# Pooling's input projection moved into the state-space stage of a decoder layer on 8 cores, its sums into the first merge round

### What does this kernel compute?

```python
def _pool_branch(u, w_pool, pool_scale, w_pool_out):   # trailing-window mean minus token
    uf = u.astype(f32)
    cs = jnp.pad(jnp.cumsum(uf, axis=1), ((0, 0), (1, 0), (0, 0)))
    for gi, w in enumerate((2, 4, 8, 16)):             # 256 channels each
        ...
        pooled = (hi - lo) / count - uf[..., lo_c:hi_c]
        outs.append(jnp.einsum('bsc,cd->bsd', pooled, w_pool[gi].astype(f32)))
    y = jnp.concatenate(outs, axis=-1) * pool_scale.astype(f32)
    return y.astype(u.dtype) @ w_pool_out

def _hybrid_mixer(h, ...):
    proj = h @ w_in                                    # 2048 -> 1024 + 1024 + 2048 + 2048
    u_ssm, u_pool, g_a, g_b = ...
    y_a = _s5_branch(u_ssm, ...)                       # z = gelu(scan output); (z @ w_val) * sigmoid(z @ w_gate)
    y_b = _pool_branch(u_pool, w_pool, pool_scale, w_pool_out)
    merged = jax.nn.sigmoid(g_a) * y_a + jax.nn.sigmoid(g_b) * y_b
    return merged @ w_out

# the layer
sh1, sc1, g1, sh2, sc2, g2 = split(silu(c) @ w_ada + b_ada)
h = layernorm(x) * (1 + sc1) + sh1
x = layernorm(ALPHA * x + g1 * hybrid_mixer(h), ln1_g, ln1_b)
h = layernorm(x) * (1 + sc2) + sh2
x = layernorm(ALPHA * x + g2 * (square(relu(h @ w_ff1)) @ w_ff2), ln2_g, ln2_b)
```

### What was edited?

- Pooling's projection (ut, uq of chunk b8 - 1) is issued on TensorE inside group b8 of the state-space stage. ScalarE evicts it into one of three small tiles, and SyncE stores these in DRAM (`up_d`, 16 stores of 128 x 520 f32). After the stage SyncE loads the eight chunks back, two buffers in turn.
- The window sums run on VectorE in the first merge round, one chunk after every second value product (0 to 3) and after every second "ga" product (4 to 7). The "pw" products stand between "ga" and "po" of that round. `w_pool` has a place of its own.
- The own tokens' transposed tile HT is laid out token tile by token tile. Its second half, while not yet written, is a sixth weight buffer for four of the six `w_ada` loads; they are consumed at up 3, up 6, uo 1 and uo 3, the other two at y 1 and y 2.
- The order in which weights rotate through the three buffers is shifted accordingly.

```diff
+COLUMNS_AT = {("up", 3): 0, ("up", 6): 1, ("uo", 1): 2, ("uo", 3): 3, ("y", 1): 4, ("y", 2): 5}
...
+    p.hold(7, "adas")
...
-    p.hold(7, "adas")
...
+        if b:
+            p.claim("ut", b - 1)
+            p.claim("uq", b - 1, 0)
+            p.claim("uq", b - 1, 1)
+    p.claim("ut", 7)
+    p.claim("uq", 7, 0)
+    p.claim("uq", 7, 1)
...
+        if mb == 0:
+            for k8 in range(8):
+                for half in range(2):
+                    p.claim("pw", k8, half)
...
-    order += [(name, n % 2) for n, name in enumerate(S5_ADA + [("wq", 0), ("wq", 1)])]
-    order += [(("glu", 0), 2), (("wpool",), 0)]
+    order += [(name, 5) for name in S5_ADA[:4]]
+    order += [(("wq", 0), 0), (S5_ADA[4], 1), (S5_ADA[5], 1), (("wq", 1), 1)]
...
-    order += [(name, (1, 0, 2)[n % 3]) for n, name in enumerate(ring[1:])]
-    order += [(("wo", 0), 0), (("wo", 1), 2), (("wo", 2), 1), (("wo", 3), 3)]
-    order += [((kind, 0, k), k % 2) for kind in ("f1", "f2") for k in range(4)]
+    order += [(name, (0, 2, 1)[n % 3]) for n, name in enumerate(ring)]
+    order += [(("wo", 0), 1), (("wo", 1), 0), (("wo", 2), 2), (("wo", 3), 3)]
+    order += [((kind, 0, k), (1, 0)[k % 2]) for kind in ("f1", "f2") for k in range(4)]
...
-    got, reach, holder = {}, [0] * 5, [None] * 5
+    got, reach, holder = {}, [0] * 6, [None] * 6
...
+    up_d = nc.dram_tensor("up", [128, 8, 1040], F32, kind="Internal").ap()
...
             return bank[b].bitcast(BF16)[:]
 
 
-        wb = [at_kb(o * KB, 16 * KB, BF16).rearrange("p (a b) -> p a b", a=16) for o in (0, 16, 168, 32, 128)]
...
+        hpT = [HTf[:, 2048 * i:2048 * (i + 1)].rearrange("p (a b) -> p a b", a=16) for i in range(2)]
...
-        xs = [carve(BIG, (30 + 2 * i) * KB, 2 * KB, BF16).rearrange("p (r g c) -> p r g c", r=2, g=4) for i in range(2)]
+        xs = [carve(BIG, 28928 + 2048 * i, 2 * KB, BF16).rearrange("p (r g c) -> p r g c", r=2, g=4) for i in range(2)]
         zt = [at_kb((192 + 2 * i) * KB, 2 * KB, BF16).rearrange("p (j q g2 h) -> p j q g2 h", j=8, q=4, g2=2) for i in range(2)]
         zT = carve(BIG, 0, 16 * KB, BF16).rearrange("p (b n) -> p b n", b=8)
 
-        upT = carve(BIG, 40 * KB, 33280, F32).rearrange("p (k j c) -> p k j c", k=8, j=8)
-        pA = carve(BIG, 73 * KB, 4160, F32).rearrange("p (j c) -> p j c", j=8)
-        pB = carve(BIG, 78 * KB, 4160, F32).rearrange("p (j c) -> p j c", j=8)
-        rct = carve(BIG, 83 * KB, 4096, F32).rearrange("p (j c) -> p j c", j=8)
-        pooledT = carve(RB, 0, 16 * KB, BF16).rearrange("p (k n) -> p k n", k=8)
+        upst = [carve(BIG, 33024 + 2080 * i, 2080, F32).rearrange("p (j c) -> p j c", j=4) for i in range(3)]
+        upT = [carve(BIG, 48 * KB + 4160 * i, 4160, F32).rearrange("p (j c) -> p j c", j=8) for i in range(2)]
+        pA = carve(BIG, 57 * KB, 4160, F32).rearrange("p (j c) -> p j c", j=8)
+        pB = carve(BIG, 62 * KB, 4160, F32).rearrange("p (j c) -> p j c", j=8)
+        rct = [carve(BIG, (67 + 4 * i) * KB, 4096, F32).rearrange("p (j c) -> p j c", j=8) for i in range(2)]
+        wpool = at_kb(164 * KB, 4 * KB, BF16).rearrange("p (r n) -> p r n", r=8)
+        pooledT = carve(BIG, 80 * KB, 16 * KB, BF16).rearrange("p (k n) -> p k n", k=8)
...
+            held = claim("adas")
+
+            def gather_columns(*place):
+
+                if place not in COLUMNS_AT:
+                    return
+                k = COLUMNS_AT[place]
+                w = weights(*S5_ADA[k])
+                for m in range(4):
+                    for kc in range(16):
+                        i = t.matmul(fb(held)[:, 4 * k + m:4 * k + m + 1], lhsT=w[:, kc, m * 128:(m + 1) * 128], rhs=crep[:, kc, 0:1], start=(kc == 0), stop=(kc == 15))
+                if k < 5:
+                    i.then_inc(adas_read, 1)
+                else:
+                    i.then_inc(bank_full[held], 1)
+
             wu = None
...
                     evicted(t, ("trp", j - 1, 0), ("trp", j - 1, 1))
                     u_rows("up", j - 1, hpT[(j - 1) % 2], wu)
+                gather_columns("up", j)
...
-                    u_rows("uo", j - 1, HT[:, :, (j - 1) * 128:j * 128], wu)
+                    u_rows("uo", j - 1, HT[:, j - 1], wu)
+                gather_columns("uo", j)
...
-            sb_ = claim("adas")
+            def pool_inputs(k8):
+
+                w = weights("wq", k8 // 4)
+                ms = slice((k8 % 4) * 128, (k8 % 4 + 1) * 128)
+                if k8 == 0:
+                    t.wait_ge(tail_rdy, 8)
+                group(("ut", k8), 16, lambda kc: w[:, kc, ms], lambda kc: tail[:, kc, :], cols=16)
+                for half in range(2):
+                    group(("uq", k8, half), 16, lambda kc: w[:, kc, ms], lambda kc: HT[:, 4 * half:4 * half + 4, kc, :])
+
...
-                for name in s5_ada(b8):
-                    w = weights(*name)
-                    for m in range(4):
-                        for kc in range(16):
-                            i = t.matmul(fb(sb_)[:, 4 * b8 + m:4 * b8 + m + 1], lhsT=w[:, kc, m * 128:(m + 1) * 128], rhs=crep[:, kc, 0:1], start=(kc == 0), stop=(kc == 15))
-                    if name != S5_ADA[-1]:
-                        i.then_inc(adas_read, 1)
-                    else:
-                        i.then_inc(bank_full[sb_], 1)
+                gather_columns("y", b8)
+                if b8:
+                    pool_inputs(b8 - 1)
+            pool_inputs(7)
             z_transposes(7)
...
                 modulation(MERGE_ADA[mb][1])
+                if mb == 0:
+                    t.wait_ge(wpool_ld, 16)
+                    t.wait_ge(pooled_rdy, 8)
+                    for k in range(8):
+                        gi, a = k // 2, k % 2
+                        for half in range(2):
+                            group(("pw", k, half), 2, lambda bs: wpool[:, 2 * gi + bs, a * 128:(a + 1) * 128],
+                                  lambda bs: pooledT[:, 2 * gi + bs, half * 512:(half + 1) * 512])
...
-                    m, hs = i // 2, slice((i % 2) * 512, (i % 2 + 1) * 512)
-                    group(("gb", mb, i), 16, lambda kc: w[:, kc, m * 128:(m + 1) * 128], lambda kc: HT[:, kc, hs])
+                    m, half = i // 2, i % 2
+                    group(("gb", mb, i), 16, lambda kc: w[:, kc, m * 128:(m + 1) * 128], lambda kc: HT[:, 4 * half:4 * half + 4, kc, :])
...
-                        i = s.activation(out=HT[:, kc, j * 128:(j + 1) * 128], in_=bb(b)[:, kk * 128:(kk + 1) * 128], func=AF.Identity, scale=sc1p[:, kc:kc + 1], bias=modA[:, 0, kc:kc + 1])
+                        i = s.activation(out=HT[:, j, kc, :], in_=bb(b)[:, kk * 128:(kk + 1) * 128], func=AF.Identity, scale=sc1p[:, kc:kc + 1], bias=modA[:, 0, kc:kc + 1])
...
+                if j == 4:
+
+                    s.wait_ge(adas_read, 4)
                 both_modulated(j)
...
+            def pool_park(k8):
+
+                bt = full(s, "ut", k8)
+                for half in range(2):
+                    n = 2 * k8 + half
+                    b = full(s, "uq", k8, half)
+                    if n >= 3:
+                        s.wait_ge(upst_out[n % 3], 16 * (n // 3))
+                    i = s.activation(out=upst[n % 3][:, :, 0:2], in_=fb(bt)[:, 8 * half:8 * half + 8].rearrange("p (j c) -> p j c", j=4), func=AF.Identity, scale=flag[:, 0:1])
+                    if half:
+                        i.then_inc(bank_free[bt], 1)
+                    s.activation(out=upst[n % 3][:, :, 2:130], in_=fb(b).rearrange("p (j c) -> p j c", j=4), func=AF.Copy).then_inc(bank_free[b], 1)
...
                 if b8:
                     z_evict(b8 - 1)
+                    pool_park(b8 - 1)
+            pool_park(7)
             z_evict(7)
...
+                else:
+                    for k in range(8):
+                        for half in range(2):
+                            b = full(s, "pw", k, half)
+                            s.activation(out=qsT[:, k, half * 512:(half + 1) * 512], in_=fb(b), func=AF.Identity, scale=pscale[:, k:k + 1]).then_inc(bank_free[b], 1)
...
+            def pool(k8):
+
+                gi = k8 // 2
+                u_ = upT[k8 % 2]
+                cur = u_
+                v.wait_ge(up_ld[k8 % 2], 16 * (k8 // 2 + 1))
...
+                v.tensor_tensor(out=pooledT[:, k8, :].rearrange("p (j c) -> p j c", j=8), in0=oth[:, :, 2:130], in1=u_[:, :, 2:130], op=ALU.subtract).then_inc(pooled_rdy, 1)
+                v.wait_ge(pooled_rdy, k8 + 1)
...
+                    if mb == 0 and i == 0:
+
+                        for n, reach in enumerate((6, 5, 5)):
+                            v.wait_ge(upst_out[n], 16 * reach)
+                        step(v.memset(pA, 0.0))
+                        step(v.memset(pB, 0.0))
                     v.tensor_tensor(out=cell(tmpA, i), in0=fb(b), in1=gate[i % 2], op=ALU.mult).then_inc(bank_free[b], 1)
+                    if mb == 0 and i % 2:
+                        pool(i // 2)
...
                 for i in range(8):
```

(122 more changed lines are left out.)

### Where does the old version spend its time?

The page is one execution under the profiler, slowest core; times in us unless marked ns, Lnnn a source line. Parts: engine busy times, 40 slices in busy tenths (PEclk is TensorE's granted clock), DMA queues, the critical chain, the costliest instruction groups (busy, mean ns, idle before and its releaser), DMA issues.

```text
span 1982.9 us, 25328 instructions; the slowest of 8 cores (1950.0 to 1982.9 us)
## 1 busy us (share of the span) xinstructions
PE 1748.6 (88%) x9769; PEld 840.2 (42%) x9769; DVE 895.1 (45%) x1508; ACT 404.9 (20%) x698; POOL 90.7 (5%) x89
## 2 busy tenths in 40 slices
PE   2238786589999999999998999999999999999995
PEld 2234443444444444444444444444444444444442
DVE  5978697847112122222466564311233114311488
ACT  1046592222211111112024310011000110011111
POOL 0000000000000000000000000000000000000000
PEclk9958897569999999999999999999999999999998
DMA  9995418993898787898742435854455534555612
GB/s 186 171 166 176 135 69 148 153 152 61 111 132 119 108 136 119 133 171 147 170 86 43 74 56 84 128 84 65 65 85 85 84 63 66 85 86 81 132 64 106
DMA packets 158644, 217.41 MB, mean 110 GB/s; under 512 B 2824, under 2 KB 147776, under 8 KB 153408
## 3 DMA queue, kind: packets, MB, share of 16 engines
q0 software_dynamic: 149840, 164.11, 55.5%
q1 hardware_dynamic: 8304, 51.09, 7.7%
q10 hardware_dynamic: 384, 0.59, 0.2%
HBM read 367.30 MB, written 12.58 MB: 192 GB/s over the span
## 4 chain that ended last, share of the span: by engine, by line
PE 71%; DMA 14%; DVE 10%; issue 4%; ACT 1%; DVEq 0%; SPq 0%; POOL 0%; ACTq 0%; POOLq 0%
PE bank L515 46%; PE bank L800 18%; DMA s_arena<-w_in 6%; DMA s_arena<-w_ada 5%; PE bank L770 4%; DMA s_arena<-w_out 1%; DVE s_arena L1504 1%; DVE s_arena L1131 1%; DVE s_arena L1132 1%; DVE s_stat L1190 1%; DVE s_arena L1467 1%; DVE s_arena L1465 1%; DMA s_arena<-ssm_b_im 1%; DMA s_arena<-w_ff 1%; DVE s_arena L1134 1%
## 5 line engine op out<-in xcount | busy, mean ns | idle before, releaser
L515 PE MATMUL bank<-s_arena 128*128 128x512 bf16 x4640 | 1026.2, 383 | 42.2 <-DMA s_arena<-w_in 25.8
L515 PEld LDWEIGHTS bank<-s_arena 128*128 128x128 bf16 x4640 | 455.9, 99 | 598.1 <-issue 69.2
L800 PE MATMUL bank<-s_arena 128*128 128x512 bf16 x2048 | 442.7, 379 | 0.0
L800 PEld LDWEIGHTS bank<-s_arena 128*128 128x128 bf16 x2048 | 200.4, 98 | 241.6
L1009 ACT ACTIVATE s_arena<-bank 128x512 bf16<-128x512 f32 x128 | 76.2, 597 | 680.1 <-PE bank L515 680.1
L1475 DVE TENSOR_TENSOR s_arena<-s_arena 128x512 bf16<-128x512 bf16 x128 | 54.4, 425 | 336.7 <-ACT s_arena L1009 336.4
L1465 DVE TENSOR_TENSOR s_arena<-bank,s_arena 128x512 f32<-128x512 f32 x128 | 88.2, 689 | 193.1 <-PE bank L800 193.0
L961 ACT ACTIVATE s_arena<-bank 128x512 f32<-128x512 f32 x96 | 57.3, 597 | 317.8 <-PE bank L515 317.8
L770 PE MATMUL bank<-s_arena 128*128 128x512 bf16 x512 | 111.5, 379 | 0.5 <-DMA s_arena<-w_out 0.5
L1467 DVE TENSOR_TENSOR s_arena<-s_arena 128x512 f32<-128x512 f32 x128 | 88.7, 693 | 14.0 <-DVE s_arena L1465 0.9
L1409 DVE TENSOR_TENSOR s_arena<-s_arena 128x512 f32<-128x512 f32 x32 | 22.2, 692 | 143.4 <-ACT s_arena L961 143.4
(11 more groups left out here) (167 smaller groups left out, 1158.5 us busy)
## 6 DMA issues: line engine op xcount, KB each, us to landing
s_arena<-w_ff POOLq DMA_DIRECT2D x32, 2048.0 KB, 15.4
s_arena<-w_ada POOLq DMA_DIRECT2D x24, 2048.0 KB, 25.0
s_arena<-w_in POOLq DMA_DIRECT2D x12, 2048.0 KB, 23.5
s_arena<-x_own SPq DMA_DIRECT2D x16, 1024.0 KB, 7.3
s_arena<-x_prev SPq DMA_DIRECT2D x8, 1024.0 KB, 9.4
s_arena<-w_out POOLq DMA_DIRECT2D x4, 2048.0 KB, 24.4
out<-s_arena SPq DMA_DIRECT2D x8, 1024.0 KB, 3.9
mats<-s_arena SPq DMA_DIRECT2D x1, 4096.0 KB, 16.6
```

Source lines behind the costliest of these rows:

```text
L515: i = t.matmul(fb(b)[:, 0:cols], lhsT=lhs(kc), rhs=rhs(kc), start=(kc == 0), stop=(kc == n - 1))
L800: i = t.matmul(fb(b), lhsT=aT[:, f, j * 128:(j + 1) * 128], rhs=w[:, f, :], start=(f == 0), stop=(f == 15))
```

### How fast was the old version?

| what | value |
|---|---|
| time, median of 3 runs | 1993.12 us (1987.72 to 2225.44) |
| the profiled execution | 1984.42 us, its span 1982.9 us |
| spans of the cores | 1950.0 to 1982.9 us, mean granted clock 0.942 to 0.947 |
| TensorE matmul busy | 1748.6 us (88%), 9769 instructions |
| VectorE busy | 895.1 us (45%) |
| ScalarE busy | 404.9 us (20%) |
| own matmuls of the helper line L515, 128x512 | 4640, busy 1026.2 us |
| chain that ended last | PE 71%, DMA 14%, DVE 10%, issue 4% |

### What was predicted before the run?

VectorE's scan was named the next limit, with TensorE's stream ending the stage at 440 to 465 us. 46 us gained, less about 15 in the first merge round and 3 in the own tiles: net about 28, 1965 us (1938 to 1994).

### Faster or slower?

New time over old: 1.0039, so close to no change.

| what | before | after |
|---|---|---|
| time, median of 20 runs each | 1989.18 us | 1997.67 us |
| ratio after to before | | 1.0039, 95% interval 1.0022 to 1.0056 |
| span of the profiled core | 1982.9 us | 1989.7 us |

The account below looks back on a forecast made before the run.

Parts of the forecast that it names:

- the DMA share there was only 0.24: Own tiles: with so low a DMA share, they were to take 8 MB of w_ada loads.
- mostly hide: 3 us lost: Own tiles: ScalarE busy 45.8 of 50 us, so four gathers of 1.9 us mostly hide; 3 us lost.
- the 8 MB of the prediction: The size given for the w_ada loads taken into the own tiles.
- The stage from the end of the own tiles to the first sigmoid: From 314 to 498 us before: 256 uq matmuls, about 57 us, fill TensorE's holes; end at 452 us, 46 us gained.
- VectorE's scan: State-space stage: named the next limit, about 92 us for eight groups, putting the floor near 435 us.
- TensorE's own stream: State-space stage: some 60 us old plus 60 us new work, a 20 us start and two weight waits; ends 440 to 465 us.
- The merge rounds were to give back 15 us: First merge round: part of the gain returned, about 15 us net; later rounds keep their pace.
- The wait for the last window sum: First merge round: the last sum starts only behind the last ga product, so TensorE waits some 9 us.
- 47 us of sums as fitting into 59 us of products: First merge round: VectorE gets about 47 us of window sums into 59 us of value, gate and ga products.
- The pw groups: First merge round: 16 evictions of 0.6 us, costing 10 us.
- a vanished wait for w_in: First merge round: a 4 us wait for w_in vanishes, reducing the loss.
- the strongest way to the other side in the prediction: Chunks read back queue behind weight traffic: sums cost 12 us instead of 6, pw 40 us late, about 2000 us.

### Why was the prediction wrong: the stage was right, both ends of the ledger were too small?

**The main cause.** The four w_ada loads that moved into the token tiles go through one buffer, one behind the other, and TensorE, which runs its stream in order, stood before two of them for 27.3 us. With their 7.2 us of small matmuls the own tiles ended 34.8 us later (349.4 us against 314.6 us). With these loads and matmuls left out the tiles ended at 314.9 us and the kernel took 1967.6 us, 0.9905 of the kernel before, where the changed kernel stands at 1.0039: the early loads cost 27 us and turned a gain of 19 us into a loss of 8 us. The 19 us are an upper bound, for that kernel does four loads less.

**The step that failed.** The prediction put the w_ada loads into the own tiles because the DMA share there was only 0.24, gave them no waits, and said that the four groups of small matmuls "mostly hide: 3 us lost". Both halves failed: 35 us were lost there, 32 us in the mean of the cores.
- A low share says that bandwidth is free, not that a transfer is short. With a single buffer, load n+1 can only be issued when load n has been consumed, and the second one fell into the stretch with token tiles and a 4 MB store: 42 us from issue to landing (which of the two made it long was not separated). With TensorE no longer waiting for them these loads still took 42, 28 and 27 us, so with the first one consumed at up 3 the others could be there at 228, 257 and 285 us. The small matmuls at up 6 stand three tiles of 7.8 us behind those at up 3, so they asked for theirs at about 209 us. With the 25.0 us that the page before has as the median of a w_ada load, the second load would have come at 211 us; it came at 228 us. The prediction had read the DMA share of 250 to 300 us; from 186 to 228 us, where the second load is on its way, it was 0.56 in the kernel before, and 0.94 with that load. Even a load of ordinary length came late: the fourth took 24.9 us, but it could be issued only at 277.5 us, when the third had been consumed, and TensorE asked for it two tiles later in its stream, 8.0 us before it landed. A load here is 2 MB as it lands in bf16; the program reads 4 MB of f32 in DRAM for it, so the 8 MB of the prediction are 16 MB read.
- The small matmuls did not hide either. With one load in place of four, nothing waited and the tiles still ended 7.25 us late. ScalarE was busy 45.8 of 50 us there, but TensorE itself was busy 45.0 us and VectorE 46.5 us, so TensorE had little idle time to give. That its work cannot hide because a tile passes through the three engines in turn is a reading of the program and was not tested.
- Traffic of the early loads slowed the tiles by 5 us on a slow core (327.05 us against 321.85 us with three loads less) and by 1.8 us in the mean of the cores: a minor part.
- The Trainium skill says (DMA: Bandwidth & Descriptors, Issuing engines are not separate DMA queues) that transfers started by different engines run on the same 16 DMA engines and interleave. The traces agree: the tiles' loads, issued by SyncE on another queue, had a median of 12.6 us beside early loads that follow each other without a pause, 7.5 us in the changed kernel and 6.1 us in the kernel before.
- The Trainium skill also says (PSUM — Partial Sum Buffer, Engine vs sequencer instructions) that matmuls start and complete in program order. The traces agree: moving three of the four groups to later places in the stream, with the loads and the work unchanged, cut the waits from 27.3 to 6.2 us and the time to 0.9938 of the kernel before.

**What held.** The stage from the end of the own tiles to the first sigmoid was forecast 46 us shorter and was 51 us shorter on the slowest core (192.5 to 141.5 us). With the 256 matmuls of pooling's projection inside the state-space stage, the granted clock between the own tiles and the merge was 0.82, where it had been 0.70 over that stretch (0.53 in its first 113 us, 0.98 in the other 71 us), and the waits for w_ada fell from 29.0 to 5.7 us. Whether VectorE's scan or TensorE's own stream set the end of the stage, as the prediction weighed it, no run separates.

**What was sized too small.** The merge rounds were to give back 15 us; they gave back 26 us in the mean of the cores (423.2 to 449.3 us). The wait for the last window sum was put at 9 us and was 14.7 to 24.0 us. With the adds of the sums left out it was 1.4 to 4.6 us and the merge rounds were 14 us shorter: this is VectorE's work, four long sums behind the second ga product. In the kernel with two chunks read back, where VectorE works through them without waiting for a chunk, they and the products between them take 35 us, beside the 29.5 us of TensorE that they stand next to. The prediction took 47 us of sums as fitting into 59 us of products, so that only the last one was left behind the last ga product; in fact four were placed behind ga products, and they did not fit. The pw groups took 12.5 us where 10 were forecast, each eviction 0.69 us and, for the first ones, a gap of 0.17 us. The forecast took 4 us off for a vanished wait for w_in; on the slowest core these waits fell from 16.1 to 7.3 us. Reading the chunks back from DRAM, the strongest way to the other side in the prediction, was not what cost: with two chunks in place of eight the ratio was 1.0058 (1.0038 to 1.0079), no better than the changed kernel, and the merge rounds took 448.9 us in the mean against 449.3 us, although the wait fell by 10 us on the slowest core. In that run the gain came back on the slowest core as waits for w_in and w_out; with the shorter sums it did not. Why is not settled.

**The sum as it came out**, means of the cores: 32 us lost in the own tiles (forecast 3), 50 us gained in the stage (forecast 46), 26 us lost in the merge rounds (forecast 15), together 8 us lost in place of 28 us gained. So 29 of the 36 us that the forecast was off lie in the own tiles. With the early loads left out, 44 us were gained before the first sigmoid and 28 us lost behind it.

### What carries over to other kernels?

Before loads are moved into a stretch with a low DMA share, lay them end to end: one buffer gives one load per landing time plus the wait for its consumer, and that timeline must run ahead of the places that consume it in an in-order engine. Work put onto an engine with free time is paid at the place where its result is first needed: count what stands in front of it on that engine from the moment its last input can be there, and not the share over the round. When a large change moves the time little, take landmarks that both kernels have and make the ledger by stretch; here on the slowest core it showed +35, -51 and +22 us where the span showed +7.

### What did the runs show of the hardware that was not expected?

- In every execution compared one core of each pair (0 and 1, 2 and 3, 4 and 5, 6 and 7) is 16 to 34 us slower than the other (24 us in the median), and which one changes from one execution to the next. In the profiled execution before, cores 1 and 3 have spans of 1982.9 and 1976.2 us, cores 0 and 2 have 1959.8 and 1950.7 us; the slower ones wait 9.5 to 16.1 us for w_in in the merge rounds, the faster ones 0 to 1.2 us. Their matmuls are the same; the nine w_ada loads of the merge rounds have a median of 25.1 us on core 1 and 22.5 us on core 0. What sets the two cores apart was not tested.
- A wait of 4.3 us for a w_out load, in the midst of the w_out matmuls, cost 2.7 us more than itself. TensorE's granted clock had fallen to its lower level (1.2 GHz) and was back at 2.4 GHz only within 8 us after work resumed at 980.3 us; the w_out matmuls took 121.1 us from first to last in place of 114.7 us, with 3.7 us more of waiting. In another execution (the kernel with the later places) a wait of 4.8 us at the same spot cost 1.3 us more than itself. The windows of the first case, the slowest core of the kernel with two chunks read back (busy time of PE, PEld, DVE, ACT, POOL, then PEclk, DMA share, GB/s):

```profile
966.00:976.00 10.00, 10.00 (x47) 4.33 (x45) 3.92 (x6) 0.00 (x0) 0.00 (x0) 1.00 1.05 241
976.00:980.00 4.00, 0.01 (x1) 0.00 (x0) 1.38 (x2) 0.00 (x0) 0.00 (x0) 0.88 1.17 168
980.00:984.00 4.00, 3.67 (x9) 1.31 (x10) 0.00 (x0) 0.00 (x0) 0.00 (x0) 0.50 1.23 197
984.00:988.00 4.00, 4.00 (x15) 1.60 (x14) 1.11 (x2) 0.00 (x0) 0.00 (x0) 0.76 1.25 209
988.00:992.00 4.00, 4.00 (x20) 1.85 (x19) 1.66 (x3) 0.00 (x0) 0.00 (x0) 1.00 0.43 71
```
